# Leaving out the unit-matrix filler products on TensorE in a two-block transformer kernel

**Profile.** How to read it: one execution, slowest core, us unless ns; L and a number is a source line. 1 busy time by engine, 2 the same in 40 slices (tenths; PEclk the granted TensorE clock), 3 DMA queues, 4 the chain that set the end, 5 groups by cost and what they waited for, 6 DMA issues and landing times. The chain is left out here.

```text
span 2131.2 us, 32374 instructions
## 1 busy us (share of the span) xinstructions
PE 2009.3 (94%) x12539; PEld 1584.0 (74%) x12539; DVE 1227.0 (58%) x1662; ACT 933.5 (44%) x1202; POOL 197.6 (9%) x193
## 2 busy tenths in 40 slices
PE   7998879999999999998999999998999899888998
PEld 5865447888888778887888788787577568777776
DVE  3366475532332244446666666888377855547887
ACT  2126544432132221223656665675253533416874
POOL 0010100000000000002101101003112220002111
PEclk9999999999999999999999999999999999999999
DMA  8108024241441540016878777995420000247996
GB/s 249 37 20 300 18 60 129 71 122 37 124 117 50 180 161 1 25 49 198 279 281 284 268 285 266 391 389 233 124 80 30 13 1 1 81 170 228 389 379 237
DMA packets 221482, 338.61 MB, mean 159 GB/s; under 512 B 50421, under 2 KB 135573, under 8 KB 221374
## 3 DMA queue, kind: packets, MB, share of 16 engines
q1 hardware_dynamic: 214238, 316.78, 44.1%
q0 software_dynamic: 7136, 20.34, 2.6%
HBM read 309.07 MB, written 26.95 MB: 158 GB/s over the span
## 5 line engine op out<-in xcount | busy, mean ns | idle before, releaser
L1883 DVE TENSOR_TENSOR moe_pass_wL<-moe_pass_w,moe_pass_wH 128x2048 fp32r<-128x2048 f32 (+1 forms) x144 | 303.4, 2113 | 109.7 <-ACT moe_pass_wH L1804 109.6
L1804 ACT ACTIVATE moe_pass_wH<-moe_pass_w 128x2048 fp32r<-128x2048 f32 (+1 forms) x144 | 254.8, 1773 | 127.1 <-PE PS L652 89.8
L1883 DVE TENSOR_TENSOR hm_pass_wL<-hm_pass_w,hm_pass_wH 128x2048 fp32r<-128x2048 f32 x60 | 135.7, 2288 | 29.4 <-ACT hm_pass_wH L1804 29.4
L650 PE MATMUL PS<-moe_pass_wL,moe_pass_xgH 128*128 128x512 f32 (+1 forms) x384 | 147.4, 384 | 4.6 <-DVE moe_pass_wL L1883 3.3
L652 PE MATMUL PS<-moe_pass_wH,moe_pass_xgH 128*128 128x512 f32 (+1 forms) x384 | 143.0, 372 | 0.0
L651 PE MATMUL PS<-moe_pass_wH,moe_pass_xgL 128*128 128x512 f32 (+1 forms) x384 | 142.9, 372 | 0.0
L650 PE MATMUL PS<-xnT_low,ffn_upH 128*128 128x512 f32 (+2 forms) x360 | 139.1, 386 | 0.3 <-PE PS L652 0.3
L652 PE MATMUL PS<-ffn_xH,ffn_upH 128*128 128x512 f32 (+2 forms) x360 | 138.9, 386 | 0.0
L651 PE MATMUL PS<-ffn_xH,ffn_up_low 128*128 128x512 f32 (+2 forms) x360 | 138.8, 386 | 0.0
L1804 ACT ACTIVATE hm_pass_wH<-hm_pass_w 128x2048 fp32r<-128x2048 f32 x60 | 112.1, 1910 | 17.7 <-DMA hm_pass_w<-in_exp_w_up 7.1
L1108 DVE TENSOR_TENSOR ffn_hT<-ffn_sg,PS 128x512 f32<-128x512 f32 x22 | 15.1, 688 | 160.8 <-PE PS L652 160.8
(11 more groups left out here) (883 smaller groups left out, 4719.1 us busy)
## 6 DMA issues: line engine op xcount, KB each, us to landing
moe_pass_w<-in_moe_w_down SPq DMA_DIRECT2D x40, 1024.0 KB, 6.8
moe_pass_w<-in_moe_w_gate SPq DMA_DIRECT2D x32, 1024.0 KB, 7.1
moe_pass_w<-in_moe_w_up SPq DMA_DIRECT2D x32, 1024.0 KB, 7.3
hm_pass_w<-in_exp_w_gate SPq DMA_DIRECT2D x40, 512.0 KB, 7.4
hm_pass_w<-in_exp_w_up SPq DMA_DIRECT2D x40, 512.0 KB, 7.0
hm_pass_w<-in_exp_w_down SPq DMA_DIRECT2D x40, 512.0 KB, 6.8
od_W<-in_od_w_in SPq DMA_DIRECT2D x12, 1024.0 KB, 10.7
moe_pass_w<-in_moe_w_gate SPq DMA_DIRECT2D x16, 768.0 KB, 6.7
```

What stands on the lines that cost most here:

```text
L650: nc.tensor.matmul(out, lh, rl, start=start, stop=False)
L1804: nc.scalar.activation(wH[:, i % S, 0:n], w[:, i % R, 0:n], ACT.Copy).then_inc(s["high"], 1)
L1883: nc.vector.tensor_tensor(wL[:, i % S, 0:n], w[:, i % R, 0:n], f32(wH[:, i % S, 0:n]), ALU.subtract) \
```

**Old kernel.**

| | before |
|---|---|
| time of the profiled execution | 2132.74 us |
| its span | 2131.2 us |
| PE (TensorE products) busy | 2009.3 us, 94% |
| DVE (VectorE) busy | 1227.0 us, 58% |
| ACT (ScalarE) busy | 933.5 us, 44% |
| mean granted TensorE clock over the span | 0.986 of full |
| filler products of `stay_busy` (L108) | 528 |
| filler turnings of `keep_awake` (L102) | 72 |

**Reference program.**

```python
def first_block(x, ...):
    for layer in range(2):
        if layer == 0:
            h = rms_norm(x, ev_mix_norm) @ ev_w_in          # q, k, v of two kinds of attention, gates
            x = x + concat([o_nsa, o_mla]) @ ev_w_out
            x = x + swiglu(rms_norm(x, ev_ffn_norm), ffn_w_gate, ffn_w_up, ffn_w_down)     # width 2816
        else:
            b_g, c_g, u = split(rms_norm(x, od_mix_norm) @ od_w_in, 3)
            x = x + short_conv_mixer(u, b_g, c_g, conv_w) @ od_w_out
            x = x + moe_swiglu(rms_norm(x, od_ffn_norm), ...)      # 8 experts of width 1408, top 2
    return x

def second_block(x, ...):
    proj = rms_norm_2(x, norm1_g) @ w_in
    y = concat([rglru_group(...), fox_group(...), rwkv7_group(...)])
    x = x + y @ w_out
    return x + hier_moe(rms_norm_2(x, norm2_g), ...)     # 4 groups of 4 experts of width 256, top 2
```

**Change tried.** All runs of fillers are left out, and so are the two helpers. No other instruction is changed, moved or added. Cut to the lines that go, with the function in which each stands:

```diff
-def keep_awake(nc, C):
-    for _ in range(24):
-        nc.tensor.transpose(C.PS[:, 7, 0:P], C.ident[:, :], C.ident[:, :])
-def stay_busy(nc, C, n, bank=7):
-    for _ in range(n):
-        nc.tensor.matmul(C.PS[:, bank, 0:P], C.ident[:, :], C.ones[:, :], start=True, stop=True)
 def norm_transpose(...):
-            keep_awake(nc, C)
...
             pe.wait_ge(s["placed"], 1)
-            stay_busy(nc, C, 8, 0)
 def norm_route(...):
-            keep_awake(nc, C)
-            stay_busy(nc, C, 13)
             turn(0)
 def paired_attention(...):
-            stay_busy(nc, C, 15 if beside else 2, TURN)
 def add_projection(...):
-            stay_busy(nc, C, 12)
             for k in range(KD):
                 pe.wait_ge(s["y_split"], k + 1)
 def split_features(...):
-            stay_busy(nc, C, 12)
...
             pe.wait_ge(s["taken"], NP + len(jobs) - 2)
-            stay_busy(nc, C, 3, (NP + len(jobs) - 3) % 8)
 def project_gate_and_input(...):
-            stay_busy(nc, C, 12)
 def plan_passes(..., busy, ...):     # busy is (10, 16, 12) and (4, 2, 17)
-            stay_busy(nc, C, busy[0])
             pe.wait_ge(s["masked"], 1)
...
-            stay_busy(nc, C, busy[1])
             pe.wait_ge(s["hot"], 1)
...
-            stay_busy(nc, C, busy[2])
 def sorted_passes(...):
-            stay_busy(nc, C, 8)
             n = passes(pe)
             gather(0, OVER > 0)
-            stay_busy(nc, C, 6)
...
             one_pass(n, False, True)
-            stay_busy(nc, C, 8, 3)
             pe.wait_ge(s["spots"], 1)
 def norms_and_hidden(...):
-            stay_busy(nc, C, 8, 4)
 def compressed_scores(...):
-            stay_busy(nc, C, 32, 0)
             pe.wait_ge(s["values_taken"], 2)
 class MiddleInput:
-        stay_busy(nc, self.C, 3, (N - 3) % 8)
 def second_inputs(...):
-            stay_busy(nc, C, 12)
             for j in range(NJ):
                 feature(j)
...
-            stay_busy(nc, C, 8, 0)
 def end_and_project(...):
-            stay_busy(nc, C, 4, 5)
             for i in range(2):
                 pe.wait_ge(s["squared"], i + 1)
```

More of the change, by code:

```diff
@@ L158, in _ @@
         def _(pe):
-            keep_awake(nc, C)
+            pass
             for t in range(NT):
```

**Estimate beforehand.** The prediction took chains of waits through all engines as the bound, with TensorE's clock falling without fillers. 20 us lost at low clock less 4 us of overrun gave +16 us, rounded to 2148 us, range 2130 to 2170.

**After the run.** Change in run time: +1.2%.

| | before | after |
|---|---|---|
| median time | 2132.32 us | 2156.39 us |
| ratio to before, 95% interval | | 1.0119, 1.0096 to 1.0143 |
| time of the profiled execution | 2132.74 us | 2157.05 us |
| its span | 2131.2 us | 2155.5 us |
| mean granted TensorE clock | 0.986 | 0.960 |

A forecast was written before the change was run, and what follows sets the result against it.

The forecast's parts named there:

- That TensorE waits for other engines where the fillers stand, so that taking them away frees little: Between the large products TensorE waits for VectorE, ScalarE or a load; in the clearest case, removing 5.5 us of fillers frees nothing.
- fillers that outlast their wait: At some places fillers overrun by a few tenths of a microsecond; over some 25 runs, an estimated 4 us comes back.
- That a bare wait brings half clock, and that a large product then comes every 0.43 us and not every 0.23: Behind lengthened waits, 3.4 us at half clock costs up to 1.7 us where TensorE sets the pace, nothing where it waits.
- That there would be 18 new low stretches with 80 us together: About 22 waits lengthen beyond 3 us, giving 18 new low stretches, some twice as long, together about 80 us.
- That TensorE sets the pace in half of that time and then loses half of it: In about half of the 80 us at low clock TensorE sets the pace and loses half: 20 us.
- The sum: Whole kernel: 20 us lost to low clock less 4 us of overrun, +16 us, rounded to 2148 us.
- The way to the other side: Low stretches fall in routing and planning, costing nothing; only the overrun shows, 2127 us; faster by over 0.2% had chance 0.08.

**Why the prediction was right.**

The cause of the 24 us is TensorE's clock. Without the fillers the mean granted clock fell from 0.986 to 0.960, and the time at half clock rose from 58 to 174 us of the span. The real products are the same in both traces; their delay against before grew by 37.2 us where only the kernel after was at half clock, and shrank by 11.5 us everywhere else. With every filler kept at its place but made over 32 rows and columns of the array, the clock was 0.959 and the kernel took 2166.56 us: what counts is that the fillers hold the clock, not that they occupy TensorE.

Point by point:

- *That TensorE waits for other engines where the fillers stand, so that taking them away frees little.* Right. In the clearest case, the wait ahead of the first routing, the turning was released by VectorE both times (the fillers there last 5.7 us, where the prediction read 5.5). The prediction took 4 us for fillers that outlast their wait, a few tenths in each of some 25 runs. The size is right and the spread is not: at 22 of 26 places the real product waited for something else, and at four it had to wait for the fillers. There the removal gave some 3 us, of which 1.0 at the compressed scores of the first attention and 1.8 in the second planning.
- *That a bare wait brings half clock, and that a large product then comes every 0.43 us and not every 0.23.* Right: 0.42 and 0.24 us behind the first routing.
- *That there would be 18 new low stretches with 80 us together.* This term was mis-sized. The clock records show 14 low stretches before and 24 after, so 10 more and not 18, but 116 us more and not 80. It is luck that the two errors, too many stretches and each too short, pull against each other. The prediction reckoned with 3.4 us for a stretch, sometimes twice that. After, single stretches lasted 17.1 us at the compressed scores, 27.3 at the first planning, 17.1 at the rwkv stage (behind the third attention) and 20.5 at the second planning: where short products and further waits follow, or products over 64 of the array's 128 rows, the clock didn't come back. The 17.1 us of the rwkv stage alone cost 6.0 us. With the fillers ahead of that stage alone put back into the kernel after, the stretch vanished and the time was 2148.58 us; with the same products put into the stage and not ahead of it, the clock still fell but was back after 6.8 us.
- *That TensorE sets the pace in half of that time and then loses half of it.* This was right by size: net of the low stretches that went away the growth was 37.2 - 5.1 - 1.8 = 30.3 us, and half of 116 us is 58 us, so a share of 0.52. The share is an average of very different places. The 27.3 us at the first planning cost 4.8 us, and the 17.1 us at the compressed scores 0.4 us (1.4 us less the 1.0 us of overrun), since TensorE waits there anyway: it is busy in 10.7 and 8.0 us of them.
- *The sum.* 20 us lost less 4 given back made +16 and 2148 us; measured was +24. With 116 us in place of 80 the prediction's own sum gives 29 less 4, or +25 us: the shortfall is the low time.
- *The way to the other side: that low stretches fall only where TensorE waits or VectorE splits weights.* It holds for part of the places. With the runs in routing, planning and expert passes alone left out, there were 72 us more at half clock and the time was 2142.61 us, 1.0037 of before (1.0023 to 1.0051); with all the other runs but that ahead of the rwkv stage left out, there were 50 us more and 2147.22 us, 1.0067 (1.0047 to 1.0088). Per us of low clock the dear places are those with products directly one behind another after the wait.

**What to carry to other kernels.**

Price a filler run by what stands behind its wait. If large products follow at once, a bare wait costs half of the low stretch (1.6 us of 3.4 here). If a long row of small products over half of the array's rows follows, the low stretch itself can get long: 17 us here, and 6 us lost from one wait of 3.8 us. That one run of fillers was worth 6.0 us by the traces, against some 10 us for the sixteen in routing, planning and expert passes together. A filler should give the array full work: over 32 rows and columns the fillers held the clock at one place and let it fall at most others. It should also end before its wait does, since it lengthens when the clock has fallen (64 recorded products over 32 rows and columns took 13.85 us at half clock, 64 over the whole array 8.34 at full clock).

**What the runs showed of the hardware.**

- The clock records of all seven traces hold only full and half. The Trainium skill, "TensorE: Matmul & The Clock Gate", section "What's actually happening", says that the gate has these two states, and this case's traces agree. The same section puts the price of warming up at under 1% of a typical kernel's span. For the start of this kernel the trace agrees: it runs products at half clock for some 10 us before 18.3 us, so at most some 5 us of 2131 are lost, by estimate. The clock's later falls are another matter: the fillers that bridge them were worth 1.2%.
- A low clock can outlast the return of work: 17.1 us with TensorE busy in 15.3 of 17.0 us, mostly by products over 64 of the 128 rows. The same products at full clock did not bring it down (1.00 over 17 us before). Fifteen full products among them brought it back in 6.8 us.
- The length of every low stretch before and after was close to 3.4 us or a multiple of it (3.4, 6.8, 10.2, 17.1, 20.5, 27.3), the last one of each trace apart.
- Whether a given wait brings the clock down, and for how long, is not a matter of its length alone. Of two windows of 10 us in the kernel before with 2.3 us idle each, one was at half clock for 3.4 us and the other at full throughout. Behind bare waits of 1.97 and 2.22 us in the kernel after the clock was at half for 3.4 and 6.8 us. And the bare wait of 4.37 us ahead of the second output projection, with the same products behind it, gave 3.4 us at half clock and 1.6 us of delay in the kernel after, but 6.8 us and 2.6 to 2.7 us in three of the experiments. So a difference of 1 or 2 us at one place between two traces says little. With the routing runs alone left out, three low stretches appeared where nothing was changed. The executions of the kernel before, 2128.3 to 2139.8 us in one series, spread by more than such stretches cost singly, 1.6 or 1.7 us; that they are what spreads them was not tested.
